# A hybrid decoder block on eight cores: a ring of five weight blocks instead of four, with half the descriptor space for GpSimd's transfers

## The chip, the cores and the metric

The kernel runs on 8 cores of one Trainium2 chip. The time is the device time of the slowest core in microseconds; before the change the median of 3 runs is 1171.43 us (1170.88 to 1173.2).

## The reference

The input is 4 sequences of 4096 tokens with 1024 channels. Cut to what matters:

```python
h = rmsnorm(x, norm1_g)
xa, ga, q, k, v, gr, sa, sb = split(h @ w_in)              # 1024 x 5120
ya = gelu(ga) * rg_lru(causal_conv4(xa))                   # recurrence over the sequence
yb = silu(gr) * headnorm(chunkwise_retention(rope(q), rope(k), v))
m  = sigmoid(sa) * (ya @ w_a) + sigmoid(sb) * (yb @ w_b)   # 512 x 1024 each
x  = x + m @ w_out                                         # 1024 x 1024
x  = x + square(relu(rmsnorm(x, norm2_g) @ w_ff1)) @ w_ff2 # 1024 x 4096, 4096 x 1024
return rmsnorm(x, norm_f_g)
```

## The kernel before

Each core has half a sequence, 2048 tokens, as four stages of 512 tokens, and before them four prefix stages over the 2048 tokens that stand ahead, which only rebuild the state of the recurrence and of the retention. All weights are cut into 30 blocks, each 128 partitions by 4096 values, 1 MB in bf16: blocks 0 to 9 are the input projection, 10 and 11 the two branches, 12 and 13 the output projection (wo), 14 to 21 the first feed-forward matrix (f1), 22 to 29 the second (f2). They come as f32 in DRAM (wblk). GpSimd's queue copies those that are not f1 blocks once to a bf16 scratch in DRAM (scr), casting on the way, and loads the f1 blocks from the f32 original every time (also casting); SyncE's queue loads the others from the scratch. All loads go into a ring in SBUF (wring) of four places of 8 KB per partition. The order in which TensorE uses the blocks is fixed when the program is built (pe_walk), and each block gets the place whose present block is used up first; a load waits until TensorE has ended that old block. Each of the two queues works through its loads in order.

Of the kernel before, what the change touches and what calls it, by code (L numbers as in the profile page):

```python
# [8 lines left out]
BF16 = mybir.dt.bfloat16  # L9
# [9 lines left out]
NST = TOK // T  # L19
# [167 lines left out]


def build_nc():
    nc = bass.Bass("TRN2", target_bir_lowering=False)  # L190

    def din(name, shape, dt=F32):
        return nc.dram_tensor(name, list(shape), dt, kind="ExternalInput").ap()
# [9 lines left out]
    def sb(name, shape, dt=F32):  # L203
        return nc.alloc_sbuf_tensor("sb_" + name, list(shape), dt).ap()
# [11 lines left out]
    H = [sb(f"h{i}", [128, 8, T], BF16) for i in range(2)]  # L216
    rstd = [sb(f"rstd{i}", [128, T]) for i in range(2)]
    sqb = sb("sqb", [128, 3, T], BF16)
    wring = sb("wring", [128, 4, 4096], BF16)
    hid = sb("hid", [128, 32, T], BF16)  # L220
    hidf = hid.rearrange("p f t -> p (f t)").bitcast(F32)
    yaT = sb("yaT", [128, 4, T], BF16)
# [195 lines left out]
    def block_of(kind, st, i):  # L418
        tile = max(st, NST)
        return (tile, BLK[kind] + (i // 4 if kind in ("sa", "sb", "pa", "pb", "wo", "f1", "f2") else 0))  # L420
# [12 lines left out]
    w_end = {}  # L433
    for pos, (kind, st, i) in enumerate(walk):
        if kind in BLK:
            key = block_of(kind, st, i)
            if key not in w_end:
# [1 line left out]
            w_end[key] = (pos, finished(kind, st, i))  # L439


    in_slot = [(NST, 0), (NST, 3), (NST, 4), (NST, 2)]
    w_place = {(NST, 0): (0, "l_s0", 16), (NST, 3): (1, "l_s1", 16), (NST, 4): (2, "l_s2", 16),
               (NST, 2): (3, "l_w3", 16)}
    w_uses = {"l_w0": 0, "l_w1": 0, "l_w2": 0, "l_w3": 1, "l_s0": 1, "l_s1": 1, "l_s2": 1, "l_s3": 0}
    w_loads = []
    w_soft = []
    for key in w_order:
        if key not in w_place:
            s = min(range(4), key=lambda s: w_end[in_slot[s]][0])  # L450
            name = ("l_s%d" if key[1] in SOFT else "l_w%d") % s
            w_uses[name] += 1
            (w_soft if key[1] in SOFT else w_loads).append((key[1], s, in_slot[s], w_end[in_slot[s]]))
            w_place[key] = (s, name, 16 * w_uses[name])
            in_slot[s] = key
# [11 lines left out]
    def x_in(st, c):  # L467

        part = "a" if c < 4 else "b" if c < 8 else "c"
        if st > NST + 1:  # L470
# [8 lines left out]
                "d_qd", "d_sct", "d_kv", "d_st", "d_rd", "d_t2", "d_pa", "d_pb", "d_wo", "d_f2"]  # L479
             + ["p_cst", "p_h", "p_xcb", "p_um", "p_hs", "p_ya", "p_rope", "p_kdc", "p_st", "p_yb", "p_m", "p_hid"]  # L480
             + ["l_xa0", "l_xa1", "l_xb0", "l_xb1", "l_xc0", "l_xc1", "l_ya", "l_yb", "l_ca", "l_cb", "l_cs", "s_oa", "s_ob"]
             + [f"l_w{i}" for i in range(4)] + [f"l_s{i}" for i in range(4)] + [f"l_c{b}" for b in range(30)])

    stack = contextlib.ExitStack()
    with stack:
# [4 lines left out]
        @block.sync  # L490
        def _(sync):
            q = Queue(sync, sems)

            def load_x(st):
                b = st % 2
                if st >= 2:

                    q.wait_ge("a_sq", stat_no["n1", st - 2, 7] + 1)
                    q.wait_ge("d_h", 8 * h_no["n1", st - 2] + 8)
                sync.dma_start(out=xbuf[b][:, 0:4 * T], in_=x_d[st][:, 0:4 * T]).then_inc(sems[f"l_xa{b}"], 16)  # L500
                sync.dma_start(out=xbuf[b][:, 4 * T:8 * T],
                               in_=x_d[st][:, 4 * T:8 * T]).then_inc(sems[f"l_xb{b}"], 16)

            def load_rotary(st):
                b = st % 2
                if st >= 2:
                    q.wait_ge("d_rope", rope_no["k", st - 2, 3] + 1)
                sync.dma_start(out=xbuf[b][:, 8 * T:XW], in_=x_d[st][:, 8 * T:XW]).then_inc(sems[f"l_xc{b}"], 16)

            sync.dma_start(out=ca, in_=ca_d).then_inc(sems["l_ca"], 16)  # L510
            load_x(0)
            load_rotary(0)
            sync.dma_start(out=stage, in_=cs_d).then_inc(sems["l_cs"], 16)

            q.wait_ge("l_s1", 16)
            load_x(1)
            load_rotary(1)
            load_x(2)
            sync.dma_start(out=cb, in_=cb_d).then_inc(sems["l_cb"], 16)
            load_x(3)  # L520
            load_rotary(2)
            load_x(4)
            load_rotary(3)
            q.wait_ge("l_c2", 16)
            sync.dma_start(out=wring[:, 3, :], in_=scr[2]).then_inc(sems["l_w3"], 16)
            load_x(5)
            load_rotary(4)

            for s, b in enumerate((0, 3, 4)):
                q.wait_ge(f"l_s{s}", 16)  # L530
                sync.dma_start(out=scr[b], in_=wring[:, s, :]).then_inc(sems[f"l_c{b}"], 16)
            load_rotary(5)
            for b, s, before, (_pos, freed) in w_loads:
                q.wait_ge(freed[0], freed[1])
                if before[0] == NST and before[1] in (0, 3, 4):
                    q.wait_ge(f"l_c{before[1]}", 16)
                q.wait_ge(f"l_c{b}", 16)
                sync.dma_start(out=wring[:, s, :], in_=scr[b]).then_inc(sems[f"l_w{s}"], 16)
            q.wait_ge("s_oa", 16 * NST)
            q.wait_ge("s_ob", 16 * NST)  # L540
# [1280 lines left out]
```

## Time and profile before

| | before |
|---|---|
| median of 3 runs | 1171.43 us |
| the profiled execution's own time | 1174.38 us |
| its span, slowest core (core 0) | 1172.7 us |
| spans of the 8 cores | 1157.6 to 1172.7 us |
| TensorE matmuls busy | 1038.6 us (89%) |
| VectorE / ScalarE / GpSimd busy | 44% / 43% / 38% |
| chain that ended last: TensorE | 71% |
| chain: loads wring<-wblk / wring<-scr | 4% / 3% |
| mean granted clock of TensorE, core 0 | 0.952 |

The busy times are of the slowest core. The chain is followed back from the last instruction, at each step to what released it. In the rows further down, "PE" is TensorE, "POOL" GpSimd and "SPq" the queue of SyncE, L686 is the matmul of the output projection, L695 that of f1 and L578 the channel-wise input projection (a line number is one of the listing above).

### The profile page before, as it was taken

What the parts mean: (1) busy time and instruction counts of PE and PEld (TensorE: products, weight loads), DVE (VectorE), ACT (ScalarE), POOL (GpSimd) and SP (SyncE); (2) the same over time, 40 slices, a digit from 0 to 9 for tenths busy, and PEclk for the clock granted to TensorE, in tenths of its full rate; (3) what the DMA queues carried; (4) which work ended last, traced back from release to release, by engine and by line L of the source; (5) the groups of instructions that cost most, each with busy time, mean ns of one, the idle gap of its engine ahead of it and who ended that gap; (6) DMA issues with size and microseconds to landing.
All of it is one profiled execution on the core that took longest, in us unless ns stands there. A gap on an engine that the chain in (4) does not pass through costs nothing.

```text
span 1172.7 us, 16118 instructions; the slowest of 8 cores (1157.6 to 1172.7 us)
## 1 busy us (share of the span) xinstructions
PE 1038.6 (89%) x5021; PEld 470.2 (40%) x5120; DVE 511.9 (44%) x724; ACT 500.1 (43%) x798; POOL 443.7 (38%) x462
## 2 busy tenths in 40 slices
PE   3688778777969999999999999999999999979995
PEld 0233233333424444444444445444444544434442
DVE  2578878754335541432556224336552332430002
ACT  2477677554524553332445433334563323133201
POOL 1244553752312884302139741021497320316400
PEclk9898789898989999999999999999999999989998
DMA  8989897893695575338555743483576335458431
GB/s 183 264 160 187 113 223 97 151 175 106 115 163 127 118 148 194 126 126 295 145 109 119 170 171 116 156 284 108 144 148 176 130 123 195 131 106 142 181 108 72
DMA packets 23458, 178.95 MB, mean 153 GB/s; under 512 B 2800, under 2 KB 2928, under 8 KB 3952
## 3 DMA queue, kind: packets, MB, share of 16 engines
q0 software_dynamic: 6528, 61.35, 33.6%
q1 hardware_dynamic: 15696, 108.18, 27.4%
q10 hardware_dynamic: 1152, 8.39, 1.7%
q8 instruction: 45, 0.74, 0.3%
q14 instruction: 37, 0.30, 0.1%
HBM read 222.99 MB, written 31.46 MB: 217 GB/s over the span
## 4 chain that ended last, share of the span: by engine, by line
PE 71%; DMA 7%; ACT 6%; issue 6%; POOL 5%; DVE 3%; ACTq 0%; another core or an unknown queue 0%; DVEq 0%; SPq 0%; POOLq 0%
PE psF L708 19%; PE psF L695 15%; PE psP L578 11%; PE psP L587 8%; PE psF L686 4%; DMA sb_wring<-wblk 4%; PE psF L587 3%; DMA sb_wring<-scr 3%; PE psX L678 2%; PE psS L569 2%; PE psY L678 2%; PE psF L578 1%; DMA sb_R<-cstage 1%; ACT L753 1%; POOL sb_hid L1501 1%
## 5 line engine op out<-in xcount | busy, mean ns | idle before, releaser
L695 PE MATMUL psF<-sb_h,sb_wring 128*128 128x512 bf16 x999 | 237.4, 386 | 10.6 <-DVE sb_h L1169 3.9
L708 PE MATMUL psF<-sb_hid,sb_wring 128*128 128x512 bf16 x998 | 230.7, 379 | 1.4
L1575 POOL TENSOR_TENSOR sb_hid<-sb_rl 128x512 bf16<-128x512 f32 x128 | 142.6, 1115 | 180.1 <-ACT sb_rl L950 179.5
L578 PE MATMUL psP<-sb_h,sb_wring 128*128 128x512 bf16 x741 | 177.0, 387 | 16.4 <-DMA sb_wring<-wblk 9.7
L695 PEld LDWEIGHTS psF<-sb_h,sb_wring 128*128 128x128 bf16 x1024 | 100.7, 99 | 138.2 <-issue 28.9
L766 ACT ACTIVATE sb_sqb<-sb_x 128x512 bf16<-128x512 f32 x128 | 77.7, 626 | 174.2 <-DVE sb_x L1306 157.1
L587 PE MATMUL psP<-sb_wring,sb_h 128*128 128x512 bf16 x568 | 145.0, 399 | 5.9 <-DVE sb_R L1247 2.4
L950 ACT ACTIVATE sb_rl<-psF 128x512 f32<-128x512 f32 x128 | 76.3, 596 | 155.2 <-PE psF L695 131.7
L708 PEld LDWEIGHTS psF<-sb_hid,sb_wring 128*128 128x128 bf16 x1024 | 97.7, 98 | 110.8
L1306 DVE TENSOR_TENSOR sb_x<-psF,sb_x 128x512 f32<-128x512 f32 x64 | 44.1, 690 | 187.6 <-PE psF L708 140.4
L578 PEld LDWEIGHTS psP<-sb_h,sb_wring 128*128 128x128 bf16 x760 | 74.7, 99 | 106.9 <-issue 26.1
L587 PEld LDWEIGHTS psP<-sb_wring,sb_h 128*128 128x128 bf16 x576 | 57.7, 101 | 79.2 <-issue 19.8
L569 PE MATMUL psS<-sb_sqb,sb_ones 128*128 128x512 bf16 x127 | 49.2, 412 | 34.6 <-ACT sb_sqb L766 34.1
L1169 DVE SCALAR_TENSOR_TENSOR sb_h<-sb_x,sb_ca,sb_rstd 128x512 bf16<-128x512 f32 x96 | 68.4, 766 | 23.2 <-ACT sb_rstd L783 23.2
L1560 POOL TENSOR_TENSOR sb_R<-sb_R,sb_sgr 128x512 bf16<-128x512 f32 x16 | 20.3, 1269 | 145.9 <-DVE sb_R L1291 145.9
L686 PE MATMUL psF<-sb_hid,sb_wring 128*128 128x512 bf16 x250 | 62.2, 390 | 11.8 <-DMA sb_wring<-scr 9.2
L1566 POOL TENSOR_TENSOR sb_hid<-sb_hid 128x512 bf16<-128x512 f32 x32 | 40.4, 1268 | 83.9 <-DVE sb_hid L1300 83.9
L943 ACT ACTIVATE sb_hid<-psP 128x512 f32<-128x512 f32 x53 | 31.3, 597 | 82.2 <-PE psP L578 70.4
L753 ACT ACT_TABLE_LOAD x45 | 57.7, 1283 | 17.4 <-PE psS L569 8.0
L1300 DVE SCALAR_TENSOR_TENSOR sb_hid<-sb_hid,psX 128x512 f32<-128x512 f32 x32 | 22.0, 688 | 92.1 <-PE psX L678 84.4
L587 PE MATMUL psF<-sb_wring,sb_h 128*128 128x512 bf16 x189 | 54.5, 438 | 6.1 <-DMA sb_wring<-wblk 6.0
L686 PEld LDWEIGHTS psF<-sb_hid,sb_wring 128*128 128x128 bf16 x256 | 25.4, 100 | 42.3 <-issue 17.0
(168 smaller groups left out, 1254.7 us busy)
## 6 DMA issues: line engine op xcount, KB each, us to landing
sb_wring<-scr SPq DMA_DIRECT2D x85, 1024.0 KB, 5.1
sb_wring<-wblk POOLq DMA_DIRECT2D x35, 1024.0 KB, 10.0
scr<-wblk POOLq DMA_DIRECT2D x19, 1024.0 KB, 18.2
sb_x<-xt SPq DMA_DIRECT2D x12, 1024.0 KB, 11.7
outT<-sb_x ACTq DMA_DIRECT2D x8, 1024.0 KB, 4.4
scr<-sb_wring SPq DMA_DIRECT2D x3, 1024.0 KB, 21.5
sb_x<-xt POOLq DMA_DIRECT2D x2, 1280.0 KB, 7.6
sb_x<-xt POOLq DMA_DIRECT2D x2, 1024.0 KB, 11.6
```

The lines of the kernel that those rows point to most:

```text
L569: pe.matmul(SB_, lhsT=ones, rhs=sqb[:, k % 3, :], start=(c == 0), stop=(c == 7)).then_inc(sems["pe_st"], 1)
L578: ins = pe.matmul(out, lhsT=w3[:, c, cols], rhs=h1(st)[:, c, :], start=(c == 0), stop=(c == 7))
L587: ins = pe.matmul(out, lhsT=h1(st)[:, c, t * 128:(t + 1) * 128], rhs=w3[:, c, :], start=(c == 0), stop=(c == 7))
L678: ins = pe.matmul(out, lhsT=w[:, c, cols], rhs=y[:, c, :], start=(c == 0), stop=(c == 3))
L686: ins = pe.matmul(out, lhsT=w3[:, c, (j % 4) * 128:(j % 4 + 1) * 128], rhs=mT[:, c, :], start=(c == 0), stop=(c == 7))
L695: ins = pe.matmul(out, lhsT=w3[:, c, (u % 4) * 128:(u % 4 + 1) * 128], rhs=H[1][:, c, :], start=(c == 0), stop=(c == 7))
L708: ins = pe.matmul(out, lhsT=w3[:, f, :], rhs=hid[:, f, :], start=(f == 0), stop=(f == 31))
L753: a.preload_act_table_set(names[0])
L766: a.activation(out=sqb[:, k % 3, :], in_=xT[st % 2][:, c, :], func=AF.Square).then_inc(sems["a_sq"], 1)
L950: a.activation(out=rl[u % 2], in_=psum(("f1", st, u)), func=AF.Relu).then_inc(sems["a_rl"], 1)
L1169: v.scalar_tensor_tensor(out=dst[:, c, :], in0=xT[st % 2][:, c, :], scalar=g[:, c:c + 1], in1=rstd[0 if nm == "n2" else 1], op0=ALU.mult, ...
L1575: p.tensor_tensor(out=hid[:, u, :], in0=rl[u % 2], in1=rl[u % 2], op=ALU.mult).then_inc(sems["p_hid"], 1)
```

## The change

The ring gets a fifth place (8 KB per partition), empty at the start, with a semaphore of its own for either queue, and the planning loop chooses among five. The 8 KB come from the space that is kept in SBUF for the descriptors of GpSimd's transfers, which goes from 16 KB (the default) to 8 KB per partition.

```diff
--- before.py
+++ after.py
@@ -187,7 +187,7 @@
 
 
 def build_nc():
-    nc = bass.Bass("TRN2", target_bir_lowering=False)
+    nc = bass.Bass("TRN2", target_bir_lowering=False, dynamic_dma_scratch_size=8192)
 
     def din(name, shape, dt=F32):
         return nc.dram_tensor(name, list(shape), dt, kind="ExternalInput").ap()
@@ -216,7 +216,7 @@
     H = [sb(f"h{i}", [128, 8, T], BF16) for i in range(2)]
     rstd = [sb(f"rstd{i}", [128, T]) for i in range(2)]
     sqb = sb("sqb", [128, 3, T], BF16)
-    wring = sb("wring", [128, 4, 4096], BF16)
+    wring = sb("wring", [128, 5, 4096], BF16)
     hid = sb("hid", [128, 32, T], BF16)
     hidf = hid.rearrange("p f t -> p (f t)").bitcast(F32)
     yaT = sb("yaT", [128, 4, T], BF16)
@@ -439,15 +439,17 @@
             w_end[key] = (pos, finished(kind, st, i))
 
 
-    in_slot = [(NST, 0), (NST, 3), (NST, 4), (NST, 2)]
+    in_slot = [(NST, 0), (NST, 3), (NST, 4), (NST, 2), None]
+    w_end[None] = (-1, None)
     w_place = {(NST, 0): (0, "l_s0", 16), (NST, 3): (1, "l_s1", 16), (NST, 4): (2, "l_s2", 16),
                (NST, 2): (3, "l_w3", 16)}
-    w_uses = {"l_w0": 0, "l_w1": 0, "l_w2": 0, "l_w3": 1, "l_s0": 1, "l_s1": 1, "l_s2": 1, "l_s3": 0}
+    w_uses = {"l_w0": 0, "l_w1": 0, "l_w2": 0, "l_w3": 1, "l_w4": 0, "l_s0": 1, "l_s1": 1, "l_s2": 1, "l_s3": 0,
+              "l_s4": 0}
     w_loads = []
     w_soft = []
     for key in w_order:
         if key not in w_place:
-            s = min(range(4), key=lambda s: w_end[in_slot[s]][0])
+            s = min(range(5), key=lambda s: w_end[in_slot[s]][0])
             name = ("l_s%d" if key[1] in SOFT else "l_w%d") % s
             w_uses[name] += 1
             (w_soft if key[1] in SOFT else w_loads).append((key[1], s, in_slot[s], w_end[in_slot[s]]))
@@ -479,7 +481,7 @@
                 "d_qd", "d_sct", "d_kv", "d_st", "d_rd", "d_t2", "d_pa", "d_pb", "d_wo", "d_f2"]
              + ["p_cst", "p_h", "p_xcb", "p_um", "p_hs", "p_ya", "p_rope", "p_kdc", "p_st", "p_yb", "p_m", "p_hid"]
              + ["l_xa0", "l_xa1", "l_xb0", "l_xb1", "l_xc0", "l_xc1", "l_ya", "l_yb", "l_ca", "l_cb", "l_cs", "s_oa", "s_ob"]
-             + [f"l_w{i}" for i in range(4)] + [f"l_s{i}" for i in range(4)] + [f"l_c{b}" for b in range(30)])
+             + [f"l_w{i}" for i in range(5)] + [f"l_s{i}" for i in range(5)] + [f"l_c{b}" for b in range(30)])
 
     stack = contextlib.ExitStack()
     with stack:
@@ -531,9 +533,10 @@
                 sync.dma_start(out=scr[b], in_=wring[:, s, :]).then_inc(sems[f"l_c{b}"], 16)
             load_rotary(5)
             for b, s, before, (_pos, freed) in w_loads:
-                q.wait_ge(freed[0], freed[1])
-                if before[0] == NST and before[1] in (0, 3, 4):
-                    q.wait_ge(f"l_c{before[1]}", 16)
+                if before is not None:
+                    q.wait_ge(freed[0], freed[1])
+                    if before[0] == NST and before[1] in (0, 3, 4):
+                        q.wait_ge(f"l_c{before[1]}", 16)
                 q.wait_ge(f"l_c{b}", 16)
                 sync.dma_start(out=wring[:, s, :], in_=scr[b]).then_inc(sems[f"l_w{s}"], 16)
             q.wait_ge("s_oa", 16 * NST)
```

## Rows read from the trace of the kernel before

**Rows 1.** Waits of TensorE and SyncE's queue (us in total, times, longest), core 0.

```profile
PE psF L686 <- DMA sb_wring<-scr: 9.2, 1, 9.2
...
PE psF L695 <- DMA sb_wring<-wblk: 3.0, 2, 1.6
...
SPq L40 <- PE psY L678: 8.3, 1, 8.3
```

**Rows 2.** Chain that ended last, 310 to 348 us (start, us, what).

```profile
310.84 30.09 DMA sb_wring<-scr
...
341.17 3.57 PE psF L686 x8
...
347.79 1.73 PE psF L686 x8
```

**Rows 3.** Timeline of GpSimd: transfers issued (start, us of issue).

```profile
78.40 1.53 POOL L1704 DMA_DIRECT2D scr<-wblk  x3 [6.76 <-DMA sb_x<-xt]
...
302.94 0.55 POOL L1704 DMA_DIRECT2D scr<-wblk  x1
312.93 0.53 POOL L1704 DMA_DIRECT2D scr<-wblk  x1
```

## The prediction

> Over most of the span TensorE is the bound: it is 89% busy, and near full in every slice but those of the first stages. The change acts where TensorE waits for a weight block. The profile has few such waits. One is 9.2 us long, in front of the second block of the output projection, and two together are 3.0 us, in front of blocks of the first feed-forward matrix [rows 1]. The first blocks of all also make TensorE wait, but they go into an empty ring, and a fifth place does nothing for them.
>
> The load behind the 9.2 us was issued at 310.84 and took 30.09 us, because GpSimd's casting copies were in flight beside it [rows 2, 3]. It could not be issued sooner: the SyncE queue had stood 8.3 us for the place, whose old block was still in use [rows 1]. With five places it takes the place that the load before it took, so it goes out near 302.5. If it still takes 30 us it lands near 332.6, and TensorE wants it at 332. Nearly all of the 9.2 us goes. The eight matmuls behind the wait took 3.57 us where later ones took 1.73, at a lower clock [rows 2]; without the pause about 2 us of that goes too. The feed-forward loads also go out one place earlier, so the 3.0 us should go. The sum is 9.2 + 2 + 3.0 = 14 us on this core. Other cores wait less, some only 3 us, and the slowest of them sets the time, and part of what is won will meet waits for ScalarE and VectorE. I take 10 us.
>
> The halved descriptor space costs nothing if three outstanding transfers fit. Three were issued within 1.53 us with the full space [rows 3], which is no sign of a full one.
>
> The strongest way to the other side: three do not fit in half the space, GpSimd stands for some 18 us, one copy's flight, at several such groups in the early stages, where its results are on the chain, and the kernel takes about 1185 us.
>
> I predict 1161.5 us, with a range of 1156 to 1170. Chances: faster 0.83, the same 0.08, slower 0.09.

## The result and the profile after

The changed kernel takes 1169.72 us, median of 20 runs; the kernel before takes 1172.86 us beside it. The ratio is 0.9977 with a 95% interval of 0.9970 to 0.9983, so the change gains 0.23%, some 2.7 us. (In some executions the cores of one die run at a lower clock and slower; the ratio leaves these out, the medians do not.) In the profiled execution (1168.77 us) the cores span 1160.3 to 1167.1 us, against 1157.6 to 1172.7 before: the slowest core is 5.6 us shorter and the fastest 2.7 us longer.

First the page of the changed kernel, of its slowest core (busy time, mean ns of one, then idle time before it and what ended most of that). L698, L581, L590 and L711 are the lines 695, 578, 587 and 708 of before, moved by three.

```profile
span 1167.1 us, 16213 instructions; the slowest of 8 cores (1160.3 to 1167.1 us)
...
PE 1038.5 (89%) x5120; PEld 468.7 (40%) x5120; DVE 524.1 (45%) x724; ACT 499.6 (43%) x798; POOL 440.1 (38%) x462
...
L590 PE MATMUL psP<-sb_wring,sb_h 128*128 128x512 bf16 x576 | 145.2, 398 | 12.2 <-DVE sb_sgr L1240 6.2
...
L689 PE MATMUL psF<-sb_hid,sb_wring 128*128 128x512 bf16 x256 | 60.5, 379 | 2.3 <-POOL sb_hid L1569 2.3
```

The output projection (L689) no longer waits for a weight block. A new wait stands at the token-wise projections (L590): 6.2 us for VectorE's rotary instruction at L1240, which empties a PSUM bank. And VectorE is busy longer with the same 724 instructions: 523.4 us in the mean of the eight cores, 514.0 before. On core 0 its scan (L1218) takes 6.7 us more in all, and L1207, of which more below, 3.8 us.

TensorE's waits on core 0 of the changed kernel (us in total, times, longest), the core whose waits are [rows 1]:

```profile
PE psP L590 <- DVE sb_sgr L1240: 6.2, 6, 1.6
PE psP L581 <- DMA sb_wring<-scr: 5.5, 2, 2.8
```

Both waits of [rows 1] for weight blocks are gone. In the kernel before the wait for VectorE's rotary instruction was 1.3 us in three pieces on seven cores (3.0 us on one); it is 6.2 us on all eight now. On this core a wait of 5.5 us has come for the blocks that are used next, those of the next stage's xa and ga. Over all cores it is not new. Before, five cores waited 3.3 to 9.2 us for the output projection's second block (4.1 us in the mean of the eight) and six waited 1.6 to 4.8 us for the next blocks (2.8 us). Now none waits for the first, five wait 2.6 to 5.5 us for the next blocks (2.5 us), and the other three 1.2 to 2.0 us for an f1 block (0.6 us). Together that is 6.9 us before and 3.1 us after. TensorE's timeline on core 0 (start, us, what, idle time before it):

```profile
337.66 1.89 PE L689 MATMUL psF<-sb_hid,sb_wring 128*128 128x512 bf16 x8
...
342.47 1.89 PE L581 MATMUL psP<-sb_h,sb_wring 128*128 128x512 bf16 x7 [2.71 <-DMA sb_wring<-scr]
...
352.55 3.61 PE L581 MATMUL psP<-sb_h,sb_wring 128*128 128x512 bf16 x16 [2.79 <-DMA sb_wring<-scr]
```

The load of the output projection's second block on the same core (its issue, and the time to landing), and then, from the chain of that core (start, us, what), the load behind the second of these waits:

```profile
L541 SPq DMA_DIRECT2D sb_wring<-scr x1: 320/320/320, 302.9 to 302.9; - x1
...
DMA to landing us min/median/max: 11.4/11.4/11.4
```

```profile
316.65 35.66 DMA sb_wring<-scr
```

The second block's load goes out at 302.9 instead of 310.8, lands after 11.4 us instead of 30.1 (4.8 to 11.4 us on the eight cores), and is there 17 us before TensorE wants it. The loads of the next two blocks, issued at 311.5 and 316.6, take 30.7 and 35.7 us (34.9 and 30.6 us before, issued at 316.7 and 323.4).

The 32 us from 324 on, before and then after (core 0; busy time of each engine, granted clock, DMA share, GB/s):

```profile
324.00:356.00 32.00, 22.07 (x88) 9.13 (x89) 10.95 (x17) 9.35 (x15) 1.85 (x2) 0.84 0.96 183
```

```profile
324.00:356.00 32.00, 25.92 (x118) 11.38 (x118) 19.90 (x31) 12.46 (x19) 2.31 (x3) 1.00 1.01 174
```

TensorE issued 118 matmuls there in place of 88. Its granted clock is 1.00 and no longer 0.84, that is 2.4 GHz without a stretch at 1.2: the matmuls with the low clock of [rows 2] came behind the 9.2 us of idleness, and without that pause they do not occur. From the first wo matmul to the first of f1 the clock is 1.00 on seven cores and 0.95 on core 5; the mean of the eight was 0.92 before. The DMA engines are full in both kernels (0.96 and 1.01). The next two blocks still land no later than before, at 342.2 and 352.3 us on core 0 against 351.6 and 354.0, but TensorE is there 12 us sooner than it was and waits for them.

The two effects are best seen by stage. These are means over the 8 cores, from the starts of the first matmul of each kind in TensorE's timelines, in us, each rounded by itself ("wo" the output projection, "f1" and "f2" the feed-forward matrices; an f1 pass is the stretch from a stage's first f1 matmul to its first f2 matmul):

| stretch | before | after |
|---|---|---|
| start to first wo | 323.9 | 323.4 |
| first stage, wo to f1 | 35.8 | 30.2 |
| f1 to f2, stages 1, 2, 3 | 91.3, 90.7, 90.5 | 92.3, 92.3, 92.3 |
| all the rest, to TensorE's last matmul | 522.7 | 522.0 |
| sum | 1155.1 | 1152.6 |

The place gains 5.6 us where TensorE waited for the output projection's second block: 3.8 us of waits for transfers, and the other 1.8 us, by difference, for the most part the low clock behind them. 4.5 us are lost again in the three f1 passes that are interleaved with the next stage's projections. With 0.6 and 0.7 us elsewhere that makes 2.4 us in the mean of the cores, near the 2.7 us of the slowest core in the runs.

The 4.5 us are themselves a difference. Where nothing else disturbed it a pass took 90.5 us before, and it takes 92.3 us now on all eight cores: some 5.6 us in three passes. On cores 0, 2 and 3 some passes were longer before (up to 94.4 us), with waits for f1 blocks on cores 0 and 3 that are gone; in the mean that gives back 1.1 us.

### The profile page after: what moved, and what is told of

It reads as the page before. It is cut to its first block, busy times and chain, and to the rows that moved or that the text cites. A ratio compares the mean times of both kernels' runs of the same rounds, so it can differ in the third digit from the quotient of the medians.

```text
span 1167.1 us, 16213 instructions; the slowest of 8 cores (1160.3 to 1167.1 us)
## 1 busy us (share of the span) xinstructions
PE 1038.5 (89%) x5120; PEld 468.7 (40%) x5120; DVE 524.1 (45%) x724; ACT 499.6 (43%) x798; POOL 440.1 (38%) x462
## 4 chain that ended last, share of the span: by engine, by line
PE 66%; DMA 9%; issue 7%; ACT 6%; POOL 6%; DVE 6%; SPq 0%; DVEq 0%; ACTq 0%; POOLq 0%
PE psF L711 19%; PE psF L698 14%; PE psP L581 11%; PE psP L590 6%; PE psF L689 3%; DMA sb_wring<-scr 3%; DMA sb_x<-xt 3%; PE psF L590 2%; PE psX L681 2%; DMA sb_wring<-wblk 2%; PE psY L681 2%; PE psS L572 2%; DVE sb_R L1218 1%; ACT L756 1%; POOL sb_R L1504 1%
## 5 line engine op out<-in xcount | busy, mean ns | idle before, releaser
L698 PE MATMUL psF<-sb_h,sb_wring 128*128 128x512 bf16 x1024 | 235.5, 382 | 6.8 <-DVE sb_h L1172 3.9
L711 PE MATMUL psF<-sb_hid,sb_wring 128*128 128x512 bf16 x1024 | 233.2, 379 | 0.0
L581 PE MATMUL psP<-sb_h,sb_wring 128*128 128x512 bf16 x760 | 179.2, 387 | 19.9 <-DMA sb_wring<-wblk 10.3
L1578 POOL TENSOR_TENSOR sb_hid<-sb_rl 128x512 bf16<-128x512 f32 x128 | 137.0, 1073 | 154.0 <-ACT sb_rl L953 154.0
L590 PE MATMUL psP<-sb_wring,sb_h 128*128 128x512 bf16 x576 | 145.2, 398 | 12.2 <-DVE sb_sgr L1240 6.2
L698 PEld LDWEIGHTS psF<-sb_h,sb_wring 128*128 128x128 bf16 x1024 | 100.2, 98 | 132.7 <-issue 15.1
L711 PEld LDWEIGHTS psF<-sb_hid,sb_wring 128*128 128x128 bf16 x1024 | 97.7, 98 | 110.8
L581 PEld LDWEIGHTS psP<-sb_h,sb_wring 128*128 128x128 bf16 x760 | 74.8, 99 | 112.1 <-issue 30.0
L590 PEld LDWEIGHTS psP<-sb_wring,sb_h 128*128 128x128 bf16 x576 | 57.4, 101 | 86.7 <-issue 27.6
L572 PE MATMUL psS<-sb_sqb,sb_ones 128*128 128x512 bf16 x128 | 49.7, 412 | 35.1 <-ACT sb_sqb L769 34.9
L1303 DVE SCALAR_TENSOR_TENSOR sb_hid<-sb_hid,psX 128x512 f32<-128x512 f32 x32 | 22.0, 688 | 90.6 <-PE psX L681 82.8
L689 PE MATMUL psF<-sb_hid,sb_wring 128*128 128x512 bf16 x256 | 60.5, 379 | 2.3 <-POOL sb_hid L1569 2.3
L590 PE MATMUL psF<-sb_wring,sb_h 128*128 128x512 bf16 x192 | 55.7, 442 | 5.5 <-DMA sb_wring<-wblk 5.5
L1218 DVE TENSOR_TENSOR_SCAN sb_R<-sb_L,sb_hstate,sb_R 128x512 f32<-128x512 f32 x12 | 31.0, 2606 | 29.0 <-POOL sb_R L1504 29.0
## 6 DMA issues: line engine op xcount, KB each, us to landing
scr<-sb_wring SPq DMA_DIRECT2D x3, 1024.0 KB, 28.1
```

The source lines that it names most:

```text
L572: pe.matmul(SB_, lhsT=ones, rhs=sqb[:, k % 3, :], start=(c == 0), stop=(c == 7)).then_inc(sems["pe_st"], 1)
L581: ins = pe.matmul(out, lhsT=w3[:, c, cols], rhs=h1(st)[:, c, :], start=(c == 0), stop=(c == 7))
L590: ins = pe.matmul(out, lhsT=h1(st)[:, c, t * 128:(t + 1) * 128], rhs=w3[:, c, :], start=(c == 0), stop=(c == 7))
L689: ins = pe.matmul(out, lhsT=w3[:, c, (j % 4) * 128:(j % 4 + 1) * 128], rhs=mT[:, c, :], start=(c == 0), stop=(c == 7))
L698: ins = pe.matmul(out, lhsT=w3[:, c, (u % 4) * 128:(u % 4 + 1) * 128], rhs=H[1][:, c, :], start=(c == 0), stop=(c == 7))
L711: ins = pe.matmul(out, lhsT=w3[:, f, :], rhs=hid[:, f, :], start=(f == 0), stop=(f == 31))
```

## Why the f1 passes are longer: the theories

What the change alters in an f1 pass is when GpSimd issues its loads. With four places it issues them after the hidden units 0, 3, 7, 10, 11, 15 and 19; with five after 2, 6, 7, 10, 14 and 15 (worked out from the planning loop). After unit 11 the kernel before has an issue and the changed one has none. This is the changed kernel there (all engines' timeline, core 0):

```profile
398.96 1.03 POOL L1578 TENSOR_TENSOR sb_hid<-sb_rl 128x512 bf16<-128x512 f32 x1
399.95 1.26 POOL L1530 TENSOR_TENSOR sb_q_r<-sb_sgr 128x512 bf16<-128x512 f32 x1
400.61 4.72 DVE L1207 SCALAR_TENSOR_TENSOR sb_R<-sb_R 128x512 f32<-128x512 f32 x1 [1.89 <-ACT sb_R L838]
401.16 0.17 POOL L1508 COPY sb_hstate<-sb_R 128x1 f32<-128x1 f32 x1
401.30 1.25 POOL L1517 TENSOR_TENSOR sb_yaT<-sb_gg,sb_R 128x512 bf16<-128x512 f32 x1
402.52 1.03 POOL L1578 TENSOR_TENSOR sb_hid<-sb_rl 128x512 bf16<-128x512 f32 x1
403.52 1.26 POOL L1530 TENSOR_TENSOR sb_k_r<-sb_rt 128x512 bf16<-128x512 f32 x1
405.26 0.68 DVE L1237 TENSOR_TENSOR sb_sgr<-psP,sb_x 128x512 f32<-128x512 f32 x1
...
406.00 1.04 POOL L1578 TENSOR_TENSOR sb_hid<-sb_rl 128x512 bf16<-128x512 f32 x1 [1.22 <-ACT sb_rl L953]
406.19 0.41 DVE L1240 TENSOR_TENSOR sb_sgr<-psP,sb_x 128x256 f32<-128x256 f32 x1
...
406.74 1.46 PE L590 MATMUL psP<-sb_wring,sb_h 128*128 128x512 bf16 x6 [1.64 <-DVE sb_sgr L1240]
```

And the kernel before at the same place:

```profile
406.94 1.04 POOL L1575 TENSOR_TENSOR sb_hid<-sb_rl 128x512 bf16<-128x512 f32 x1
407.92 0.60 POOL L1689 DMA_DIRECT2D sb_wring<-wblk  x1
408.55 1.28 POOL L1527 TENSOR_TENSOR sb_q_r<-sb_sgr 128x512 bf16<-128x512 f32 x1
408.57 3.15 DVE L1204 SCALAR_TENSOR_TENSOR sb_R<-sb_R 128x512 f32<-128x512 f32 x1 [1.88 <-ACT sb_R L835]
409.75 0.20 POOL L1505 COPY sb_hstate<-sb_R 128x1 f32<-128x1 f32 x1
409.89 1.27 POOL L1514 TENSOR_TENSOR sb_yaT<-sb_gg,sb_R 128x512 bf16<-128x512 f32 x1
411.12 1.50 POOL L1575 TENSOR_TENSOR sb_hid<-sb_rl 128x512 bf16<-128x512 f32 x1
411.65 0.68 DVE L1234 TENSOR_TENSOR sb_sgr<-psP,sb_x 128x512 f32<-128x512 f32 x1
```

VectorE's instruction at L1207 (L1204 before), with two inputs in SBUF, takes 0.69 us where GpSimd lets it alone. While GpSimd's instructions run one behind the other it makes no headway: 3.15 us in the kernel before, where it ends with GpSimd's next instruction stretched to 1.50 us, and 4.72 us in the changed one, through four such instructions and a copy. There it ends at 405.33, in the 1.22 us in which GpSimd stands idle after the fourth. The rotary instructions behind it read PSUM and one SBUF operand and keep their 0.68 and 0.41 us, but they start late, and TensorE waits 1.64 us for the bank.

The Trainium skill's page "SBUF — State Buffer", section "Who interferes with whom", says that a VectorE instruction with two SBUF inputs contends with a GpSimd instruction that reads SBUF, and that one with at most one SBUF input, outside VectorE's two-port modes, does not. These traces agree: 4.72 against 0.69 us for the first kind; for the second 0.68 us, in the kernel before beside a GpSimd instruction (L1234 at 411.65).

Theory A: this shift of GpSimd against VectorE makes the loss. Rival B: the halved descriptor space, or the fifth place or its traffic, makes it.

## The experiments

The first four ran together on one chip, where the kernel before took 1175.38 us, the fifth on another, where it took 1175.14 us. On the first of these chips the stretch from wo to f1 was 38.3 us with four places, not 35.8, so ratios are a little better there by themselves; the passes where nothing else disturbs them take 90.5 us on both chips.

**Five places, GpSimd's issues where the kernel before has them.**

```diff
-            soft = list(w_soft)
+            soft = []
+            for n, (b, s, before, (pos, freed)) in enumerate(w_soft):
+                st = NST + n // 8
+                if st < LAST:
+                    step = (("wo", 3), ("f1", 0), ("f1", 3), ("f1", 7), ("f1", 10), ("f1", 11), ("f1", 15), ("f1", 19))[n % 8]
+                    pos = max(pos, walk_pos[step[0], st, step[1]])
+                soft.append((b, s, before, (pos, freed)))
```

> Five places and half the descriptor space, but GpSimd issues each f1 load at the point of its program where the kernel before issues it (after hidden units 0, 3, 7, 10, 11, 15, 19 of each of the first three stages and after the fourth wo tile), which is never earlier than with the change. Theory A (the fifth place gains about 5.6 us at the first output projection, and the moved issues of GpSimd take back about 4.4 us in the three f1 passes, because a VectorE instruction there waits longer for GpSimd and TensorE then waits for VectorE's evictions): the time from the first f1 matmul to the first f2 matmul goes from 92.3 back to 90.5 us in the second and third stage, TensorE's waits for VectorE's rotary eviction fall from 6.2 us in all to about 1.3, and the kernel takes about 1165 us, ratio to the kernel before near 0.993. Rival B (half the descriptor space, or the fifth place itself, costs it): f1 to f2 stays at 92.3 us and the kernel near 1169.7 us, ratio 0.998.

Measured: 1166.64 us, ratio 0.994 (0.9922 to 0.9958). From f1 to f2 it takes 90.5, 90.4 and 90.4 us. TensorE's wait on core 0 is back at its old size, with VectorE's instruction at 3.12 us:

```profile
PE psP L590 <- DVE sb_sgr L1240: 1.3, 3, 0.4
```

VectorE's busy time is back at 513.9 us in the mean of the cores. The stretch from wo to f1 keeps its gain (30.2 us; 31.5 us in the next experiment and in the last). The profiled execution is not a typical one: core 5 reached the output projection at 341.0 us, the others between 322.7 and 327.6, and it took 1174.59 us; the f1 passes take 90.4 to 90.9 us on all its cores. So neither the fifth place nor the half space is the loss. Of B only the traffic is left, since this experiment moves the transfers too; the last one settles that.

**Five places, two issues moved.** The fifth f1 block's issue goes from after unit 7 to after unit 10, the sixth's from 10 to 11.

```diff
+                    if b in (18, 19):
+                        pos = max(pos, walk_pos["f1", st, 10 if b == 18 else 11])
```

> The changed kernel with only two of GpSimd's issues put off in each of the first three stages: the fifth f1 block's from after hidden unit 7 to after unit 10, the sixth's from after unit 10 to after unit 11. Theory A says that the stretch that matters is the one after unit 11, where the kernel before has an issue and the changed one has none, and VectorE's instruction on the gated input takes 4.72 instead of 3.15 us: f1 to f2 returns to about 90.5 us and the kernel to about 1165 us. If another of the moved issues (after units 2, 6 and 14 instead of 3, 7 and 19) makes the loss, f1 to f2 stays at 92.3 us. Rival B: 92.3 us and 1169.7 us.

Measured: 1166.83 us, ratio 0.9939 (0.9919 to 0.9959); f1 to f2 90.7, 90.7 and 90.8 us; VectorE's instruction 3.11 us. The points after units 2, 6 and 14, which stay as in the changed kernel, therefore make at most 0.3 us of it. This leaves the issue that is taken away after unit 7 and the one that is put in after 11; the next experiment and the last point to the second.

**Four places, one issue moved,** the sixth f1 block's from after unit 11 to after unit 14.

```diff
+                    if b == 19:
+                        pos = walk_pos["f1", st, 14]
```

> The kernel before, four places and the full descriptor space, with one issue of GpSimd put off in each of the first three stages: the sixth f1 block's from after hidden unit 11 to after unit 14, where the changed kernel has one. Theory A: f1 to f2 goes from 90.5 to about 92.3 us in each of the three stages, with the same waits for the rotary eviction as in the changed kernel, and the kernel takes about 1178 us, ratio near 1.004. Rival B: nothing changes, 90.5 us and 1172.9 us, ratio 1.000.

Measured: 1186.23 us, ratio 1.0099 (1.0067 to 1.0131); f1 to f2 94.0, 92.7 and 92.5 us in the mean, on cores 0, 4 and 7 92.4 or 92.5 us in all three. VectorE's instruction (start, us) takes what it takes in the changed kernel:

```profile
404.79 4.74 DVE L1204 SCALAR_TENSOR_TENSOR sb_R<-sb_R 128x512 f32<-128x512 f32 x1 [1.88 <-ACT sb_R L835]
```

The loss can be made in a kernel with four places and the full descriptor space. The kernel is slower than A said, since putting the load off also has a price that I had left out: on the slowest core TensorE waits 4.85 us for an f1 block. The total is therefore no clean measure of A, but VectorE's 4.74 us and the waits at L1237 (6.3 us in six pieces, as in the changed kernel) are.

**Four places, half the descriptor space.**

```diff
-    nc = bass.Bass("TRN2", target_bir_lowering=False)
+    nc = bass.Bass("TRN2", target_bir_lowering=False, dynamic_dma_scratch_size=8192)
```

> The kernel before with the descriptor space halved and nothing else. Theory A: no difference, ratio 1.000 within 0.001, f1 to f2 at 90.5 us, GpSimd's groups of three issues still 1.53 us. Rival B: GpSimd waits for room at its issues or is slower in them, f1 to f2 near 92.3 us and a ratio near 1.004.

Measured: 1175.22 us, ratio 1.0001 (0.999 to 1.0011), f1 to f2 90.7, 90.6 and 90.6 us. GpSimd issues three casting copies in the same time as in [rows 3]:

```profile
78.62 1.53 POOL L1704 DMA_DIRECT2D scr<-wblk  x3 [7.10 <-DMA sb_x<-xt]
```

The half space is free in this kernel.

**Five places, a pause of GpSimd in the issue's stead.** No transfer is moved. The changed kernel gets six memsets of one column after unit 11.

```diff
+    pad = sb("pad", [128, 24])
...
+                    if u == 11:
+                        for _i in range(6):
+                            p.memset(pad[:, 6 * (st - NST) + _i:6 * (st - NST) + _i + 1], 0.0)
```

> The changed kernel with no transfer moved: only six memsets of one column each (some 0.1 us apiece) of a small unused tile stand in GpSimd's program after hidden unit 11 of the first three stages, where the kernel before has the issue of a transfer. If what matters is GpSimd's own order in time against VectorE, and not when or where the transfer lands: VectorE's instruction on the gated input takes about 3.1 instead of 4.7 us, f1 to f2 goes from 92.3 to about 90.7 us in each of the three stages and the kernel to about 1166 us, ratio near 0.994. If it is the transfer itself (its traffic, its place in the ring), nothing changes: 92.3 us and a ratio of 0.998.

Measured: 1166.66 us, ratio 0.9921 (0.989 to 0.9952); f1 to f2 90.7, 90.6 and 90.6 us. The timeline of core 0:

```profile
401.45 0.26 POOL L1654 MEMSET sb_pad<- 128x1 f32 x6
401.67 1.26 POOL L1531 TENSOR_TENSOR sb_q_r<-sb_sgr 128x512 bf16<-128x512 f32 x1
402.11 1.37 DVE L1208 SCALAR_TENSOR_TENSOR sb_R<-sb_R 128x512 f32<-128x512 f32 x1 [1.87 <-ACT sb_R L839]
402.88 0.64 POOL L1509 COPY sb_hstate<-sb_R 128x1 f32<-128x1 f32 x1
403.41 0.68 DVE L1238 TENSOR_TENSOR sb_sgr<-psP,sb_x 128x512 f32<-128x512 f32 x1
```

All transfers and places are those of the changed kernel, and the loss is gone. So it is neither traffic nor the ring, but how GpSimd's instructions lie in time beside VectorE's. That VectorE's instruction came down to 1.37 us, not to 3.1, was not expected: here it got through at GpSimd's first boundary, before the small copy, which took 0.64 instead of 0.20 us. Why the boundary let it in here and not in the changed kernel stays open; the pause is 0.26 us long.

## Why the predicted gain came out too high

The forecast was 1161.5 us, a gain of 10 us; measured is 1169.72, a gain of 2.7 us (0.23%, interval 0.17 to 0.30%). The direction was right and the range of 1156 to 1170 us just holds the time, but the size is a quarter of what was forecast. **The main cause of the measured outcome is two effects of almost equal size: the fifth place took 5.6 us off the stretch from the first output projection to the first f1 matmul (35.8 to 30.2 us, mean of the cores), where TensorE waited for transfers, and the load issues that it moved in GpSimd's program put 4.5 us on the three f1 passes (272.6 to 277.0 us in all).** An f1 pass is the stretch from a stage's first f1 matmul to its first f2 matmul, in which the next stage's projections are interleaved. Two kernels with five places that do not have the second effect took 0.994 and 0.9921 of the time before, a gain of 7 and 9 us where 10 was forecast.

- *The wait for the second block of the output projection goes, since its load is issued earlier.* Right as a mechanism: that wait is gone on every core. But the 9.2 us and the 2 us of low clock were those of the worst core; the mean of that wait was 4.1 us, and three cores did not have it at all. From the output projection to f1 the cores took between 31.8 and 38.9 us before, 35.8 in the mean, and the shortest after the change is 28.1, so the mean could not give 11 us. This term was sized too large.
- *The load goes out near 302.5 us and still takes its 30 us.* Half right: it went out at 302.9 us and took 11.4 us (4.8 to 11.4 on the eight cores), so that wait went with 17 us to spare. The loads of the next two blocks took 31 and 36 us (35 and 31 before). The forecast had no term for TensorE reaching them 12 us sooner: on core 0 it then waited 5.5 us for them, and the stretch fell by 6.4 us and not by 11. Over the cores these waits did not grow (2.8 us before, 2.5 us after).
- *Without the pause TensorE keeps its clock.* Right on that core: granted clock 0.84 before, 1.00 after in the 32 us around it.
- *The waits for f1 blocks (3.0 us on the slowest core) go, as their loads are issued one place earlier.* On that core they went; three others got one of 1.2 to 2.0 us. **This is the step that failed: the moved issues were counted only as transfers, and not as instructions in GpSimd's program.** With them gone from one point, GpSimd's tensor instructions ran beside a VectorE instruction with two SBUF inputs, which took 4.72 instead of 3.15 us; the rotary instructions behind it came late, and TensorE waited 1.6 us more for them in each of three passes, which took 92.3 us instead of an undisturbed 90.5. Shown from three sides: with five places and the issues at their old points the passes take 90.4 to 90.5 us instead of 92.3 and the kernel 0.994 of the time before; with the changed kernel's transfers untouched and a pause of 0.26 us in GpSimd's program, once per pass, they take 90.6 to 90.7 us and the kernel 0.9921; and with four places, the full descriptor space and one issue moved VectorE's instruction takes the same 4.74 us and the passes at least 92.4 us (the kernel 1.0099, in part because that load also comes late).
- *Halving the descriptor space costs nothing.* Right: by itself it gave 1.0001 (0.999 to 1.0011), and three transfers in a row were still issued by GpSimd in 1.53 us.
- *Other cores wait less, and part of the gain meets waits for ScalarE and VectorE* was put at 4 of 14 us as a lump. A new wait for VectorE did come, and the passes took 4.5 us more, but not because TensorE arrived sooner: it vanished with a pause on another engine.

The forecast named a descriptor space too small for three transfers as the way to the other side, and had no price for a change in the order of GpSimd's program, which is what came.

## What to carry to other kernels

When a ring gets another place, list the points at which each queue now issues its loads. If that queue belongs to a computing engine, these issues are instructions among its others: look at what they separated, above all at instructions of VectorE with two SBUF operands beside GpSimd's. A wait that is read off one core is that core's; take the range over all cores before it enters a sum. And when a wait goes, TensorE comes sooner to what follows: compare when the next transfers land with when it will then want them.

## What was not expected of the hardware

- One VectorE instruction with two SBUF inputs (128x512 f32) took 0.69 us alone and 1.37, 3.15 or 4.72 us beside GpSimd's tensor instructions. The last three are one place of the program in three kernels; there each kernel's value is the same within 0.1 us in the three passes. At some boundaries between two of them it got in, and the next one then grew (1.50 instead of 1.03 us); at others it did not, and waited through four of them and a copy, until GpSimd stood idle. What decides that, no run here shows. VectorE's rotary instruction on PSUM and one SBUF operand (128x512) took 0.66 to 0.69 us at each of its 48 places, before and after.
- A pause of 0.26 us on GpSimd, once in each of three stages, took 5.1 us off the kernel's three f1 passes (277.0 to 271.9 us), nearly all that the change had added to undisturbed ones (three times 90.5 to 92.3 us).
